# Hybrid decoder step on one core: step tables per engine, four early weight units, and the last convolution triple chunk by chunk

**Profile.** How to read it: one execution, slowest core, us unless ns; L and a number is a source line. 1 busy time by engine, 2 the same in 40 slices (tenths; PEclk the granted TensorE clock), 3 DMA queues, 4 the chain that set the end, 5 groups by cost and what they waited for, 6 DMA issues and landing times.

```text
span 1406.1 us, 21754 instructions
## 1 busy us (share of the span) xinstructions
PE 1318.2 (94%) x8348; PEld 1304.3 (93%) x8348; DVE 711.9 (51%) x1276; ACT 406.8 (29%) x805; POOL 169.6 (12%) x197
## 2 busy tenths in 40 slices
PE   5888887878988999999999999999999999999997
PEld 5888787878977999999999999999999999999997
DVE  5456545564547557435445344354443544587342
ACT  5455433443433342112111011121110212254222
POOL 2243333342232000000000000000000000041000
PEclk9898987899998999999999999999999999999999
DMA  7421100100112331311111111111111111111221
GB/s 188 116 77 34 31 19 18 33 18 20 31 46 63 91 69 37 87 53 47 47 45 45 45 45 45 45 45 45 45 45 47 47 55 32 53 42 49 69 68 46
DMA packets 115404, 73.09 MB, mean 52 GB/s; under 512 B 3402, under 2 KB 113894, under 8 KB 115336
## 3 DMA queue, kind: packets, MB, share of 16 engines
q1 hardware_dynamic: 114744, 70.46, 18.3%
q0 software_dynamic: 592, 1.93, 0.5%
q10 hardware_dynamic: 16, 0.00, 0.0%
HBM read 67.79 MB, written 5.54 MB: 52 GB/s over the span
## 4 chain that ended last, share of the span: by engine, by line
PE 77%; ACT 5%; DVE 4%; issue 3%; POOL 2%; SPq 0%; DMA 0%; ACTq 0%; DVEq 0%; POOLq 0%
PE acc L1618 70%; PE aux L1633 3%; PE aux L1758 2%; ACT prob L978 2%; PE aux L1618 1%; POOL sq_sum L859 1%; PE aux L1677 1%; DVE prob L1336 1%; ACT sq_new L1170 1%; ACT w_hi L871 0%; POOL tok L512 0%; ACT o_tok L1012 0%; DVE ropea L1293 0%; DVE ropea L1270 0%; DVE w_lo L552 0%
## 5 line engine op out<-in xcount | busy, mean ns | idle before, releaser
L1618 PE MATMUL acc<-xg_hi,w_hi 128*128 128x352 f32 x960 | 312.1, 325 | 0.0
L1618 PE MATMUL acc<-xg_lo,w_hi 128*128 128x352 f32 x960 | 307.8, 321 | 0.0
L1618 PE MATMUL acc<-xg_hi,w_lo 128*128 128x352 f32 x960 | 307.8, 321 | 0.0
L1618 PE MATMUL acc<-a_hi,w_hi 128*128 128x352 f32 x768 | 247.7, 323 | 0.0
L1618 PE MATMUL acc<-a_lo,w_hi 128*128 128x352 f32 x768 | 246.1, 320 | 0.0
L1618 PE MATMUL acc<-a_hi,w_lo 128*128 128x352 f32 x768 | 245.9, 320 | 0.0
L1618 PE MATMUL acc<-act_hi,w_hi 128*128 128x352 f32 x624 | 215.1, 345 | 6.1 <-issue 6.1
L1618 PE MATMUL acc<-act_lo,w_hi 128*128 128x352 f32 x624 | 208.6, 334 | 0.0
L1618 PE MATMUL acc<-act_hi,w_lo 128*128 128x352 f32 x624 | 208.3, 334 | 0.0
L871 ACT ACTIVATE w_hi<-w_st 128x1024 fp32r<-128x1024 f32 x102 | 107.3, 1052 | 324.2 <-PE acc L1618 322.4
L1531 DVE TENSOR_TENSOR xt<-acc,xt 128x352 f32<-128x352 f32 x192 | 100.3, 523 | 179.1 <-PE acc L1618 178.1
(11 more groups left out here) (198 smaller groups left out, 1486.6 us busy)
## 6 DMA issues: line engine op xcount, KB each, us to landing
w_st<-in_w_up SPq DMA_DIRECT2D x32, 512.0 KB, 4.1
w_st<-in_w_down SPq DMA_DIRECT2D x32, 512.0 KB, 3.4
w_st<-in_w_in SPq DMA_DIRECT2D x22, 512.0 KB, 4.0
w_st<-in_w_o SPq DMA_DIRECT2D x8, 512.0 KB, 4.0
w_st<-in_w_ple_gate SPq DMA_DIRECT2D x8, 512.0 KB, 4.4
x_nat<-in_x_prompt SPq DMA_DIRECT2D x11, 352.0 KB
x_col<-in_x_prompt SPq DMA_DIRECT2D x8, 484.0 KB
out<-y_col SPq DMA_DIRECT2D x8, 484.0 KB
```

Of the source, the lines that this page charges most:

```text
L1618: ins_ = pe.matmul(out, w[a][cols], x[b][tile_], start=(k == 0 and p == 0), stop=(k == len(terms) - 1 and p == 2))
```

**Starting point.**

| | us |
|---|---|
| median of three runs (lowest, highest) | 1407.72 (1406.45, 1408.22) |
| the profiled execution | 1407.92 |
| its span, first to last instruction | 1406.1 |
| PE busy in the span | 1318.2 (94%) |
| DVE, ACT, POOL busy | 711.9, 406.8, 169.6 |

**Reference program.**

```python
h = rmsnorm(x, g_mix_norm)
z = h @ w_in                                   # 1024 -> 2304
q, k, v, b_gate, c_gate, hc = jnp.split(z, SPLITS, axis=-1)
q = rope(rmsnorm(q...), pos); k = rope(rmsnorm(k...), pos)
u = c_gate * hc
o_attn = ...        # window 128, 8 heads on 2 kv heads, a sink per head
                    # (samples: against a cache of 128 keys each)
conv = conv_w[0] * u_full[:, 0:s_len]          # u_full: two old positions and u
for j in range(1, CONV_K): conv = conv + conv_w[j] * u_full[:, j:j + s_len]
o_conv = b_gate * conv
mixed = concat([rmsnorm(o_attn, g_attn_out), rmsnorm(o_conv, g_conv_out)])
x = x + mixed @ w_o
x = x + square(relu(rmsnorm(x, g_mlp_norm) @ w_up)) @ w_down     # 4096 wide
x = x + sigmoid(rmsnorm(x, g_ple_norm) @ w_ple_gate) * (p @ w_ple)
```

**Patch.**

1. `plan_inproj` is called once for each of PE, ACT, DVE and POOL, with a table of offsets for that engine. Offsets are fractions of a fill; on PE a step with a fraction of a half or more goes into the middle of the next fill (behind its fourth of eight row blocks), elsewhere the fraction only sorts. Tiles 3 to 8 start later; the starts alternate.
2. Units 2 to 5 have a buffer each (`w_early`, over the attention buffers from `tok` on), so their loads wait for nothing; SP issues units 2 and 3 ahead of x tiles 4 and 6. x tiles are squared and normed two to a fill, turned from fill 2 on; ACT's step B of the first tile waits until unit 5 is split.
3. The last triple's second and third unit go chunk by chunk: (16,0), (17,0), (16,1), (17,1), (16,2), (17,2) as fills 48 to 53. First taps are made per chunk. The norm's sum for chunk c stands inside the next fill, reciprocal and norm are separate, and norm, casts and low parts of the convolution half are counted in quarters; the first out unit waits by quarters, inside its fills. The tail of the convolution is turned and stored behind the first out unit's second fill; `sq_sum` is cleared at the end.

```diff
-    fills += [(u, c, u + EXTRA) for u in range(U_CONV, U_OUT) for c in range(NCH)]
+    fills += [(u, c, u + EXTRA) for u in range(U_CONV, U_OUT - 2) for c in range(NCH)]
+    fills += [(u, c, u + EXTRA) for c in range(NCH) for u in (U_OUT - 2, U_OUT - 1)]
...
+EARLY = (2, 3, 4, 5)
+GATED = [next(g for g, f in enumerate(FILLS) if f[:2] == (U_OUT - 1, c)) for c in range(NCH)]
...
-X_NORM_AT = {0: [4], 1: [5], 2: [6], 3: [7], 4: [8], 5: [9, 10], 6: [11]}
-X_SQUARE_AT = {-1: [4], 0: [5], 1: [6], 2: [7], 3: [8], 4: [9, 10], 5: [11]}
-X_TURN_AT = {3: [(1, k) for k in range(4)], 4: [(1, k) for k in range(4, 8)],
-             6: [(2, k) for k in range(4)], 7: [(2, k) for k in range(4, 8)]}
+X_NORM_AT = {0: [4, 5], 1: [6, 7], 4: [8], 5: [9, 10, 11]}
+X_SQUARE_AT = {-1: [4, 5], 0: [6, 7], 3: [8], 4: [9], 5: [10, 11]}
+X_TURN_AT = {2: [(1, 0), (1, 1), (1, 2), (1, 3)], 3: [(1, 4), (1, 5), (1, 6), (1, 7)], 6: [(2, 0), (2, 1), (2, 2), (2, 3)], 7: [(2, 4), (2, 5), (2, 6), (2, 7)]}
-VEC_AT = 6
-CACHE_AT = 8
+VEC_AT = 9
+CACHE_AT = 10
...
+STARTS = {1: 7.0, 2: 11.0, 0: 14.5, 3: 19.0, 4: 22.5, 5: 28.0, 6: 31.5, 7: 37.0, 8: 40.5}
+PE_STEPS = {'B': -0.1, 'S': 3.0, 'Q': 4.2, 'P': 5.75, 'V': 7.0, 'R': 7.3, 'W': 8.1, 'O': 10.15}
+ACT_STEPS = {'B': -0.2, 'E': 1.95, 'S': 3.0, 'Q': 4.2, 'P': 5.8, 'V': 7.2, 'R': 7.2, 'W': 8.0, 'N': 9.15}
+DVE_STEPS = {'B': -0.1, 'E': 1.4, 'S': 3.35, 'Q': 4.35, 'P': 5.8, 'V': 7.0, 'R': 7.3, 'W': 8.1, 'O': 10.3}
+POOL_STEPS = {'B': -0.05, 'E': 0.6, 'Q': 4.1, 'D': 6.2, 'W': 8.5}
+SAMPLE_LATE = {'N': 1.5, 'O': 1, 'E': 0.0, 'P': -1, 'Q': 0.0, 'S': 0.0, 'W': 0.5, 'R': 1.0, 'V': 0.5}
...
+    for t, g in STARTS.items():
+        todo += [(g + off + (SAMPLE_LATE.get(step, 0) if t == 0 else 0), step, t) for step, off in steps.items()]
+    for g, step, t in sorted(todo, key=lambda x: (x[0], "kKCSNPBOVRQEDW".find(x[1]))):
+        at[int(g)].append((g % 1 >= 0.5, step, t))
...
+                if n in EARLY:
+                    src = in_unit(unit_of_load(n))
+                    sp.dma_start(w_early[:, EARLY.index(n), :].rearrange("p (k n) -> p k n", k=src.shape[1]), src)\
+                        .then_inc(early_landed[EARLY.index(n)], 16)
...
-            load(0)
-            load(1)
+            for n in range(3):
+                load(n)
             load_x(4)
-            load(2)
             load_x(5)
+            load(3)
             load_x(6)
-            load(3)
             load_x(7)
             load(4)
+            load(5)
             filled(sp, "x", 0, KT - 1)
-            load_x(8)
-            load(5)
-            for t in range(9, NX):
+            for t in range(2 * XPC, NX):
                 load_x(t)
...
+                if g == GATED[0] + 1:
+                    invert_conv(0)
                     norm_conv(0)
-                if g == 3 * U_OUT - 1:
+                if u == U_OUT - 2:
+                    acc_done(dve, g)
+                    conv_taps(j, c)
+                if g == GATED[1]:
                     mix_conv(0)
-                    norm_conv(1)
+                if g == GATED[1] + 1:
+                    invert_conv(1)
...
+            norm_conv(1)
             mix_conv(1)
+            invert_conv(2)
             norm_conv(2)
             mix_conv(2)
+            for c in range(NCH):
+                dve.memset(sq_sum[:, chunk(c)], 0.0).then_inc(sums_cleared, 1)
...
+            def within(g, c, fresh):
                 def wait(k):
...
+                    if k == KT // 2 and g:
+                        for half_, step, t in at_pe[g - 1]:
+                            if half_:
+                                attend(step, t)
+                    if k == KT - 2 and g - 1 in GATED:
+                        sum_over_features(GATED.index(g - 1))
...
+            def mixed(c):
+                def wait(k):
+                    if k >= KT - CT:
+                        pe.wait_ge(mix_lo, CT * c + k - (KT - CT) + 1)
+                    if k == KT - 2 and c == 0:
+                        sum_over_features(NCH - 1)
...
-                        fill(c, s, act_in)
-                        if first and s == 0 and c == 0:
-                            sum_over_features(NCH - 1)
+                        fill(c, s, act_in, None, mixed(c) if first and s == 0 else None)
+                        if first and s == 0 and c == 1:
+                            turn_tail()
```

More of the change, by code:

```diff
@@ L104, in plan_inproj @@
+POOL_STEPS = {'B': -0.05, 'E': 0.6, 'Q': 4.1, 'D': 6.2, 'W': 8.5}
+SAMPLE_LATE = {'N': 1.5, 'O': 1, 'E': 0.0, 'P': -1, 'Q': 0.0, 'S': 0.0, 'W': 0.5, 'R': 1.0, 'V': 0.5}
+def plan_inproj(steps, cache):
     at = {g: [] for g in range(3 * U_OUT)}
+    todo = []
     for b in range(DEC_B):
[L106 to L114, removed]
@@ L150, in plan_aux @@
         names += [("x", c, k) for c, k in X_TURN_AT.get(g, [])]
-        if g > 3 * U_OUT - NCH:
-            names.append(("norm", g % NCH - 1, 0))
-        for step, t in at[g]:
+        for _, step, t in at[g]:
             names += [(step, t, u) for u in uses_of(step, t)]
-    names += [("tail", 0, 0), ("norm", NCH - 1, 0)]
+        if g + 1 in names_norm:
+            names.append(("norm", names_norm[g + 1], 0))
+    names += [("norm", NCH - 1, 0), ("tail", 0, 0)]
     plan, filled, turn, uses = {}, 0, 0, [0] * NAUX
@@ L158, in plan_aux @@
         filled += 1
-        if n[0] in "VWO":
+        if n[0] in "VWO" or n[0] == "tail":
             bank = NAUX - 1
+        elif n == ("norm", NCH - 1, 0):
+            bank = NAUX - 2
         else:
@@ L827, in _ @@
                     add_squares((u - U_CONV) // 3 * NCH + c)
-                for step, t in at[g]:
+                for _, step, t in at_pool[g]:
                     consume(step, t)
@@ new lines, in _ @@
+                        e.then_inc(acc_free[bank], 1)
+                    if which == 1:
+                        acc_done(act, g)
+                        if c == 0:
+                            act.wait_ge(late_set, 2)
+                            act.wait_ge(u_state, j + 1)
+                            if j == 0:
+                                filled(act, "Q", 0, 5)
+                        first = vec[:, V_CW + j:V_CW + j + 1]
+                        for cols, tokens in conv_parts(c):
+                            if tokens is None:
+                                e = act.activation(conv[:, j, 0:NS].rearrange("p (b s) -> p b s", s=DEC_T),
+                                                   u_s[:, :, 0:DEC_T], ACT.Copy, scale=first)
+                            else:
+                                e = act.activation(conv[:, j, NS + tokens[0]:NS + tokens[1]],
+                                                   u_p[:, tokens[0]:tokens[1]], ACT.Copy, scale=first)
+                            e.then_inc(conv_first, 1)
@@ L1121, in _ @@
                     act.activation(xg_hi[:, n, chunk(c)], xg_tmp[:, f % 2, :], ACT.Copy).then_inc(xg_hi_ready, 1)
+                    if f == 1:
+                        bank = filled(act, "tail", 0, 0)
+                        frees(act.activation(tail_tok[:, :], bank[0:2 * (DEC_B + 1), :], ACT.Copy), "tail", 0, 0)
             def roots(bank_of, ones_before, inverted_before):
@@ L1396, in mix_conv @@
             def mix_conv(c):
-                dve.wait_ge(mix_hi, c + 1)
-                dve.tensor_tensor(act_lo[:, 4:8, chunk(c)], conv[:, :, chunk(c)], act_hi[:, 4:8, chunk(c)],
-                                  ALU.subtract).then_inc(mix_lo, 1)
+                for k in range(CT):
+                    dve.wait_ge(mix_hi, CT * c + k + 1)
+                    dve.tensor_tensor(act_lo[:, CT + k, chunk(c)], conv[:, k, chunk(c)], act_hi[:, CT + k, chunk(c)],
+                                      ALU.subtract).then_inc(mix_lo, 1)
@@ L1786, in _ @@
                     pe.wait_ge(acc_free[g % NACC], g // NACC)
-                fresh = g in (0, U_CONV, U_CONV + 2)
-                fill(c, n % 2, act_in, g % NACC, lo_of_h_ready(c) if fresh else None)
+                fill(c, n % 2, act_in, g % NACC, within(g, c, g in (0, U_CONV, U_CONV + 2)))
                 if g == VEC_AT:
```

232 lines of the change are left out of this document (122 added, 110 removed).

**Outcome.** New time over old: 0.9608, so faster.

The changed kernel takes 1352.59 us, median of four runs (1348.20 to 1355.55), against 1407.59 before: ratio 0.9608, 95% interval 0.9574 to 0.9641. The forecast was 1343, with a range of 1322 to 1378.

The account below looks back on a forecast made before the run. PE was taken to bound the first 447 us, with 65 us of standing still and some lower clock. Gains of 8 + 31.6 + 21.8 + 3 = 64.4 from 1407.9 gave 1343.5, stated as 1343, range 1322 to 1378.

Parts of the forecast that it names:

- The bound and the tables: First 447 us: PE bounds the kernel and stands still 65 us together; separate engine tables remove most waits.
- eight waits at O: Attention-output transposes on PE wait 29.5 us for ACT's scaling of `o_tok`; this should go nearly whole.
- Fills 9 to 26: Second stretch, 151.6 us before: floor 112.3 plus 8 of waits, so 120, a gain of 31.6.
- fills 27 to 50: Third stretch, 177.8 us before: floor 144.4 plus 12 allowed for waits, so 156, a gain of 21.8.
- W4: PE's step W of tile 4, middle of fill 31: waits 1.9 us for DVE's low parts of R.
- S6: PE's step S of tile 6, in fills 27 to 50: has 0.6 us to spare.
- a granted clock above 0.95: Sign of success: PE's granted clock between 70 and 330 us, with fills of 5 us and more gone.
- The start: To fill 8's end: early loads stop SP's waits, norms come two to a fill; ends at 63, gain 8.
- the early loads bring nothing: Rival for the start: x tile 7 lands as late as before, 1351 us; within the forecast's 0.60.
- The tail: Fill 50's end to out unit 1, 46.4 us before: DVE's chain, chunk 0 gated two fills earlier; gain 3.
- Half back: Rival: steps put early make others wait, so the two long stretches keep half their gain; 1370 us, chance 0.20.
- The slower case: Rival: the wait at W grows through E, POOL's split and ACT's casts, 8 us more per tile; 1423, chance 0.07.

Follow-up runs that it names:

- the kernel with filled waits: The changed kernel with matmuls nobody reads put ahead of PE's W of tiles 4 and 6 and inside S of tiles 6 and 8: 1344.67 us, ratio 0.9541.
- the unit order: The changed kernel with the last six conv fills again unit by unit, unit 16 in three chunks, then unit 17: 1350.78 us, ratio 0.9596.

**Why the prediction was right, step by step.**

**The bound and the tables.** The time was within 10 us and the reason held: eight waits at O went from 29.5 to 1.0, and with one table for all engines they are back (34.3) and so is the time. Fills 9 to 26 came to 121.7 where 120 was said. The walk found four waits of 0.3 to 1.5 us there, for banks at Q1 and for DVE at the sample's scores; the trace has four of that size, but others: 1.8 for `k_parts`, 1.4 for `pt_lo`, 1.0 for `o_tok` and 0.8 for ACT's `kc` at the sample's scores. (Two slips in its sums are too small to matter: nine fills of 3.87 are 34.8, not 34.7, and 1.3 times 9.7 is 12.6, not 12.4.)

**The term that was mis-sized is fills 27 to 50**: 156 said, 164.6 in the profiled run. The floor of 144.4 was right. In the kernel with filled waits PE is busy 152.68, of which the 48 added matmuls are some 7.7 at 0.16 us each: 145.0 is left. W4 was found with 1.9 us and took 2.40, W6 the same; S6 was given 0.6 us to spare and waits 1.74, for a bank that DVE's low part of P has to empty. Together the waits are 8.3, less than the 12 allowed. What was left out is that 1.7 to 2.4 us of standing still can bring the lower clock, which the prediction took to go with the waits at O (its sign, a granted clock above 0.95, failed here at 0.93): 155.97 busy less 144.4 is 11.6 in the profiled run, and 5.4 and 6.2 in the two runs where two of the four waits were followed by it (149.78 and 150.60 busy). The prediction charged the clock for the long waits it saw (2.2 for one at O) and not for the short ones it foresaw.

**The start was right in time and wrong in its step.** 8 said, 8.1 measured. But the loads are not what did it, as the prediction put it with SP's 44.7 us: with the waits of SP put back fill 8 ends 0.8 later, with the old tables of x 6.3 later, and counted from the end of the first fill 0.6 and 8.8 later. The prediction did have the norms in its sum ("two to a fill"), as a consequence of the loads; the tables that they stand in were the cause. Its rival that the early loads bring nothing named the right part and the wrong price.

**The tail was right in time and wrong in its step, too.** 3 said, 2.5 measured; chunk 0's low parts end 17.3 us after fill 50 (366.8), chunk 1's 29.7 and chunk 2's 35.8, where 18, 30 and 36.5 were walked. But gating chunk 0 earlier, which the step put forward as what is new, is worth nothing: the unit order takes as long. What of the other new parts there (quarters, a later tail, sums inside fills) gives the 2.5 was not taken apart and stays open. One thing took back a gain, where the walk kept the 7.2 us from the last low part to unit 1: with the low parts in quarters the last fill of out unit 0 ends 0.9 us after the last of them (386.2), where it took 6.5 before, but unit 1 starts 8.0 after it and not 7.2, because PE then waits 5.1 for ACT's `xt`, behind 1.10 of clearing `sq_sum` and 1.23 of a weight split on DVE. That POOL and DVE would hold each other up here, from the earlier trace rows, was right; the rule of the Trainium skill (SBUF — State Buffer, Who interferes with whom) says so of operations with two SBUF inputs, and the 1.82, 4.85 and 6.73 us above agree.

**The rivals.** Half back did not happen, and its mechanism is there all the same: each of the orders of E, P and R on VectorE that ran has its waits, and evenly spaced tiles cost 24 us. The slower case had the right ring (E, POOL's split, R, W) and needed 8 us per tile where it takes 2.4.

**What to carry to other kernels.**

When you sum the waits that a new order leaves, charge each with the matmuls behind it at the lower clock (here 11.6 us for four waits of 1.7 to 2.4, 2.9 each in the mean, but from none to some 5, half of the 10.2 us that one stretch lasted), and look at PE's busy time against a floor of full-clock work, since the list of waits doesn't show it. If such a wait can't be moved, matmuls that nobody reads can stand in it: 7.9 us here. And undo each part of a change alone before you believe in its reason: two of the four stretches came out in time for a reason that was not the one given.

**What the hardware showed.**

A wait of PE of 1.74 us was followed by a granted clock of 0.50 in some executions and 1.00 in others, with the same instructions around it; with useless matmuls the four places were followed by 1.00. With that it fits that after scatters over 7.4 us (1348.2 to 1355.6) and the kernel with four filled waits over 3.0.

A DVE operation that takes 0.82 us took 2.89 beside POOL's split of a weight unit, 2.07 more, so that W, which waits 2.40 behind it, would wait some 0.3 without that (an estimate from the two durations). In the other orders of E and P the same split made 0.82 into 2.98 and 0.42 into 2.20. To move the split was not tried.
